# Expert weights in longer runs per partition, with the channels of the gated rows and of the normalised rows regrouped to match

**Profile.** The page is one execution under the profiler, slowest core; times in us unless marked ns, Lnnn a source line. Parts: engine busy times, 40 slices in busy tenths (PEclk is TensorE's granted clock), DMA queues, the critical chain, the costliest instruction groups (busy, mean ns, idle before and its releaser), DMA issues. The chain is left out here.

```text
span 2434.2 us, 37009 instructions
## 1 busy us (share of the span) xinstructions
PE 1922.7 (79%) x12206; PEld 1175.1 (48%) x12207; DVE 849.6 (35%) x2087; ACT 382.8 (16%) x961; POOL 159.1 (7%) x210
## 2 busy tenths in 40 slices
PE   5999998499899988960877777777777777778771
PEld 4455488377567874450434444444343443434430
DVE  2211210477445772136222222222232322233225
ACT  1100000177444661110000000000000000000002
POOL 0200000123111110002000000000000000000003
PEclk8999999599796999975988888888898888989885
DMA  6845100235545532044799999999999999999976
GB/s 222 289 158 170 69 18 17 58 80 166 155 115 139 138 102 93 0 152 165 286 381 385 381 386 379 343 371 374 341 326 368 369 378 366 330 324 335 365 287 216
DMA packets 256129, 583.96 MB, mean 240 GB/s; under 512 B 19388, under 2 KB 48164, under 8 KB 256036
## 3 DMA queue, kind: packets, MB, share of 16 engines
q1 hardware_dynamic: 219144, 483.59, 57.3%
q0 software_dynamic: 16416, 60.89, 6.8%
q10 hardware_dynamic: 20480, 38.29, 4.9%
HBM read 518.95 MB, written 63.77 MB: 239 GB/s over the span
## 5 line engine op out<-in xcount | busy, mean ns | idle before, releaser
L1181 PE MATMUL bank<-wd,act_t 128*64 128x512 f32 x880 | 277.3, 787 | 28.9 <-ACT act_t L1214 14.2
L1146 PE MATMUL bank<-ident,xe 128*128 128x128 f32 x292 | 65.2, 372 | 284.9 <-DMA xe<-slots_in 284.9
L1192 DVE TENSOR_TENSOR xe_mid<-bank,gain_half 128x512 f32<-128x512 f32 x55 | 38.0, 692 | 638.0 <-PE bank L1146 638.0
L350 PE MATMUL bank<-x,win 128*128 128x512 f32 x480 | 209.2, 593 | 1.9 <-ACT x L387 1.9
L1198 ACT ACTIVATE act_h<-bank 128x256 f32<-128x256 f32 (+1 forms) x64 | 26.4, 413 | 1167.4 <-PE bank L1162 473.3
L1162 PE MATMUL bank<-wg,xe_t 128*64 128x256 f32 x1760 | 200.7, 380 | 3.6 <-DMA wu<-in_exp_w_up 2.0
L1162 PE MATMUL bank<-wu,xe_t 128*64 128x256 f32 x1760 | 200.1, 379 | 0.0
L1146 PEld LDWEIGHTS bank<-ident,xe 128*128 128x128 f32 x292 | 44.6, 186 | 298.7 <-DMA xe<-slots_in 298.1
L1181 PEld LDWEIGHTS bank<-wd,act_t 128*64 128x64 f32 x880 | 85.7, 182 | 189.6 <-issue 189.6
L1162 PEld LDWEIGHTS bank<-wg,xe_t 128*64 128x64 f32 x1760 | 138.3, 137 | 80.1 <-issue 34.5
L1162 PEld LDWEIGHTS bank<-wu,xe_t 128*64 128x64 f32 x1760 | 139.9, 137 | 50.1
(11 more groups left out here) (292 smaller groups left out, 2062.4 us busy)
## 6 DMA issues: line engine op xcount, KB each, us to landing
wg<-in_exp_w_gate SPq DMA_DIRECT2D x64, 2048.0 KB, 11.2
wu<-in_exp_w_up SPq DMA_DIRECT2D x64, 2048.0 KB, 16.1
wd<-in_exp_w_down SPq DMA_DIRECT2D x64, 2048.0 KB, 12.7
ada<-in_ada_w SPq DMA_DIRECT2D x24, 1024.0 KB, 6.0
slots_out<-zeros POOLq DMA_DIRECT2D x32, 512.0 KB, 7.3
qk_rows<-xt POOLq DMA_DIRECT2D x28, 512.0 KB, 3.6
xe<-slots_in ACTq DMA_DIRECT2D x110, 128.0 KB, 6.0
slots_out<-oe ACTq DMA_DIRECT2D x110, 128.0 KB, 5.7
```

The source lines that it names most:

```text
L350: mm = pe.matmul(bank[:, 4 + i % 2, :], win[:, k, c0:c0 + P], ht[:, k, half * 512:half * 512 + 512], start=(k == 0), stop=(k == DC - 1))
L1146: mm = pe.transpose(rows_t[:, k * P:(k + 1) * P], xe[buf][:, k * P:(k + 1) * P], ident[:, :])
L1181: mm = pe.matmul(bank[half * HB:(half + 1) * HB, DOWN, :], flat[:, at:at + HB], w, **ends)
```

**Starting point.**

- time, median of 3: 2439.38 us (2437.58 to 2440.52)
- profiled execution, span: 2434.2 us
- TensorE busy: 1922.7 us (79%)
- VectorE busy: 849.6 us (35%)
- ScalarE busy: 382.8 us (16%)
- DMA packets: 256129, 583.96 MB
- w_gate, w_up, w_down loads: 64 each, 2048 KB each; 11.2, 16.1 and 12.7 us from issue to landing

**Computes.**

```python
h = rms_norm(x, norm_moe_g[l]) * (1 + sc_m) + sh_m      # sc_m, sh_m: one value per channel
aff = jax.nn.sigmoid(hf @ router_w)                     # hf: h as (1024, 1024), router_w: (1024, 64)
...                                                     # top 2 experts of one group of 8
def expert_rows(args):
    xb, e = args                                        # rows of one expert
    return (jax.nn.silu(xb @ w_gate[e]) * (xb @ w_up[e])) @ w_down[e]
...                                                     # w_gate, w_up: (1024, 512), w_down: (512, 1024)
x = x + g_m * moe_ffn(h, ...)
return rms_norm(x, norm_final_g)
```

**Patch.** A contraction may take its channels in any order, if both factors take the same one. Before, partition p held rows p, p+128, ... of a weight matrix; a run of w_gate or w_up that is contiguous in HBM was one row of 512 values (2 KB), and one of w_down a row of 1024 values (4 KB). Now partition p holds rows 8p to 8p+7 of w_gate and w_up, one run of 16 KB, and of w_down rows 2q and 2q+1 of each half, two runs of 8 KB. To match this, the normalised rows are written with their channels regrouped by a strided read on VectorE, the router's weights are loaded in the same order, and the gain and shift per channel are turned into that order by a transpose, a store to HBM and a load from it, during the compression stage. The transposes of the gated rows read every second column. The buffers, the number of loads, their bytes and the order of all work in the expert stage stay as they are.

```diff
--- before.py
+++ after.py
@@ -115,6 +115,7 @@
...
     slots_in = dram("slots_in", [IN_ROWS, D])
+    moe_rows = dram("moe_rows", [2, D])
     slots_out = dram("slots_out", [OUT_ROWS, D])
@@ -135,7 +136,8 @@
...
         gain_attn = sb("gain_attn", [P, 8])
-        gain_moe = sb("gain_moe", [P, 8])
+        moe_cols = sb("moe_cols", [P, 2, DC])
+        moe_perm = sb("moe_perm", [P, 2, DC])
         param_cols = sb("param_cols", [P, 72])
@@ -508,8 +510,9 @@
...
                 dve.wait_ge(s_col_ev, columns_before(N_SL))
-                link(dve.tensor_scalar(gain_moe[:, :], mod_cols[:, 32:40], 1.0, None, ALU.add))
-                link(dve.tensor_tensor(gain_moe[:, :], gain_moe[:, :], param_cols[:, 56:64], ALU.mult))
+                link(dve.tensor_copy(moe_cols[:, 0, :], mod_cols[:, 24:32]))
+                link(dve.tensor_scalar(moe_cols[:, 1, :], mod_cols[:, 32:40], 1.0, None, ALU.add))
+                link(dve.tensor_tensor(moe_cols[:, 1, :], moe_cols[:, 1, :], param_cols[:, 56:64], ALU.mult))
         proj.close()
@@ -527,6 +530,7 @@
...
         w1 = cp("w1", [P, 32, P])
+        moe_turned = cp("moe_turned", [2 * DC, P])
         pos_rows = cp("pos_rows", [64, HD])
@@ -556,6 +560,9 @@
...
         s_cumst = sem("s_cumst")
+        s_moe_t = sem("s_moe_t")
+        s_moe_st = sem("s_moe_st")
+        s_moe_ld = sem("s_moe_ld")
 
@@ -569,6 +576,11 @@
...
                     sp.dma_start(lam_in[:, i, :], v[0:1, :].to_broadcast([P, 32])).then_inc(s_ld2, 16)
+                sp.wait_ge(s_moe_t, 2)
+                sp.dma_start(moe_rows.rearrange("s (k p) -> (s k) p", p=P), moe_turned[:, :]).then_inc(s_moe_st, 16)
+                sp.wait_ge(s_moe_st, 16)
+                sp.dma_start(moe_perm[:, :, :], moe_rows.rearrange("s (p k) -> p s k", k=DC)).then_inc(s_moe_ld, 16)
+                sp.wait_ge(s_moe_ld, 16)
                 sp.wait_ge(s_cum, 1)
@@ -602,6 +614,7 @@
...
                 pe.transpose(bank[0:64, 0, 0:64], pos_rows[:, :], ident[0:64, 0:64]).then_inc(s_post, 1)
+                pe.transpose(bank[0:2 * DC, 1, 0:P], moe_cols[:, :, :].rearrange("p s k -> p (s k)"), ident[:, :]).then_inc(s_moe_t, 1)
                 pe.wait_ge(s_blk, 1)
@@ -655,6 +668,8 @@
...
                 dve.sem_inc(s_blk, 1)
+                dve.wait_ge(s_moe_t, 1)
+                dve.tensor_copy(moe_turned[:, :], bank[0:2 * DC, 1, 0:P]).then_inc(s_moe_t, 1)
 
@@ -860,9 +875,10 @@
...
         wd = [e_("wd0", [P, FC, D])]
-        gate_v = exp_w_gate[0].rearrange("e (k p) f -> e p k f", p=P)
-        up_v = exp_w_up[0].rearrange("e (k p) f -> e p k f", p=P)
-        down_v = exp_w_down[0].rearrange("e (k p) d -> e p k d", p=P)
+        gate_v = exp_w_gate[0].rearrange("e (p k) f -> e p k f", k=DC)
+        up_v = exp_w_up[0].rearrange("e (p k) f -> e p k f", k=DC)
+        down_v = exp_w_down[0].rearrange("e (h q c) d -> e q h (c d)", h=2, c=2)
+        by_pairs = lambda w: w[:, :, :].rearrange("p (h c) d -> p h (c d)", h=2)
         s_gu = [sem(f"s_gu{i}") for i in range(2)]
@@ -918,13 +934,13 @@
...
             def _(sp):
-                sp.dma_start(rw[:, :, :], router_w.rearrange("(k p) e -> p k e", p=P)).then_inc(s_ld4, 16)
+                sp.dma_start(rw[:, :, :], router_w.rearrange("(p k) e -> p k e", k=DC)).then_inc(s_ld4, 16)
                 sp.dma_start(rb[:, :], router_b.rearrange("(a e) -> a e", a=1).to_broadcast([P, NE])).then_inc(s_ld4, 16)
...
                 sp.dma_start(wu[0][:, :, :], up_v[0]).then_inc(s_gu[0], 16)
-                sp.dma_start(wd[0][:, :, :], down_v[0]).then_inc(s_dn[0], 16)
+                sp.dma_start(by_pairs(wd[0]), down_v[0]).then_inc(s_dn[0], 16)
                 sp.dma_start(wg[1][:, :, :], gate_v[1]).then_inc(s_gu[1], 16)
@@ -980,8 +996,8 @@
...
                     act.wait_ge(s_tr4, n + 1)
-                    act.activation(h2_t[:, k, g * 512:g * 512 + 512], bank[:, 0, :], ACT.Identity, bias=mod_cols[:, 24 + k:25 + k],
-                                   scale=gain_moe[:, k:k + 1]).then_inc(s_h_a, 1)
+                    act.activation(h2_t[:, k, g * 512:g * 512 + 512], bank[:, 0, :], ACT.Identity, bias=moe_perm[:, 0, k:k + 1],
+                                   scale=moe_perm[:, 1, k:k + 1]).then_inc(s_h_a, 1)
                 act.wait_ge(s_log, 1)
@@ -993,15 +1009,16 @@
...
                     link(dve.reciprocal(rs_moe[:, 2, t:t + 1], rs_moe[:, 1, t:t + 1]))
-                    dve.tensor_scalar(xn[:, t, :], x1[:, t, :], rs_moe[:, 2, t:t + 1], None, ALU.mult).then_inc(s_xn4, 1)
+                    dve.tensor_scalar(xn[:, t, :].rearrange("p (k q) -> p k q", k=DC), x1[:, t, :].rearrange("p (q k) -> p k q", k=DC),
+                                      rs_moe[:, 2, t:t + 1], None, ALU.mult).then_inc(s_xn4, 1)
 
...
                     dve.wait_ge(s_tr4, m + 1)
-                    dve.tensor_scalar(h2_t[:, k, g * 512:g * 512 + 512], bank[:, 1, :], gain_moe[:, k:k + 1],
-                                      mod_cols[:, 24 + k:25 + k], ALU.mult, ALU.add).then_inc(s_h_v, 1)
+                    dve.tensor_scalar(h2_t[:, k, g * 512:g * 512 + 512], bank[:, 1, :], moe_perm[:, 1, k:k + 1],
+                                      moe_perm[:, 0, k:k + 1], ALU.mult, ALU.add).then_inc(s_h_v, 1)
 
@@ -1165,7 +1182,8 @@
...
             for m in range(FC if full else FC // 2):
-                mm = pe.transpose(bank[:, ACT_T, m * P:(m + 1) * P], act_h[buf][:, m * P:(m + 1) * P], ident[:, :])
+                columns = act_h[buf][:, m // 2 * 2 * P:(m // 2 + 1) * 2 * P].rearrange("p (q c) -> p c q", c=2)[:, m % 2, :]
+                mm = pe.transpose(bank[:, ACT_T, m * P:(m + 1) * P], columns, ident[:, :])
             return mm
@@ -1188,7 +1206,7 @@
...
             out_rows = as_rows(xe_t[:, :, :].rearrange("p k t -> p (k t)")[:, 0:DC * n])
-            gain, shift = (gain_moe[:, :], mod_cols[:, 24:32]) if full else (gain_half[:, :], shift_half[:, :])
+            gain, shift = (moe_perm[:, 1, :], moe_perm[:, 0, :]) if full else (gain_half[:, :], shift_half[:, :])
             dve.tensor_tensor(mid_rows, as_rows(rows_t[:, 0:DC * n]), wide_t(gain), ALU.mult).then_inc(s_mid, 1)
@@ -1253,7 +1271,7 @@
...
                     sp.wait_ge(s_down, n + 1)
-                    sp.dma_start(wd[b][:, :, :], down_v[ds(n, 1)].rearrange("a p k d -> p (a k) d")).then_inc(s_dn[b], 16)
+                    sp.dma_start(by_pairs(wd[b]), down_v[ds(n, 1)].rearrange("a p h n -> p (a h) n")).then_inc(s_dn[b], 16)
 
@@ -1373,8 +1391,8 @@
...
                 apart = lambda ap: ap.rearrange("p (h j) -> p h j", h=2)
-                link(dve.tensor_copy(side_by_side(gain_half[:, :]), apart(gain_moe[:, :])))
-                link(dve.tensor_copy(side_by_side(shift_half[:, :]), apart(mod_cols[:, 24:32])))
+                link(dve.tensor_copy(side_by_side(gain_half[:, :]), apart(moe_perm[:, 1, :])))
+                link(dve.tensor_copy(side_by_side(shift_half[:, :]), apart(moe_perm[:, 0, :])))
                 for h in range(2):
@@ -1442,7 +1460,7 @@
...
                             sp.dma_start(wu[0][:, :, :], up_v[ds(e, 1)].rearrange("a p k f -> p (a k) f")).then_inc(s_v_load, 16)
-                            sp.dma_start(wd[0][:, :, :], down_v[ds(e, 1)].rearrange("a p k d -> p (a k) d")).then_inc(s_v_load, 16)
+                            sp.dma_start(by_pairs(wd[0]), down_v[ds(e, 1)].rearrange("a p h n -> p (a h) n")).then_inc(s_v_load, 16)
                             sp.dma_start(xe[0][:, :], slots_in[ds(start, EB), :]).then_inc(s_v_load, 16)
```

**Predicted.** The DMA engines' rate was taken to set the expert loop's pace through the rows' load, with TensorE (139.53 of 180 us) as floor. The sum was 2439 - 56 + 2 = 2385 us, range 2310 to 2480.

**After the run.** New time over old: 1.0277, so slower.

The changed kernel takes 2512.55 us (2502.02 to 2524.03), against 2439.95 us for the kernel before beside it: 1.0277 times as long, with an interval of 1.0228 to 1.0325 (the two medians alone divide to 1.0298). The medians are 73 us apart. The prediction was 2385 us, faster; the range of 2310 to 2480 us does not hold the result.

A forecast was written before the change was run, and what follows sets the result against it.

The forecast's parts named there:

- What the loop waits for: Expert loop: TensorE waits 241.9 us for the next expert's rows and 2.0 us for weights.
- What the long runs save: Expert weight loads: 2048 fewer packets at 14 ns each save 1.8 us of DMA time per expert.
- half of the saving reaches the loop: Expert loop: 0.9 of the 1.8 us per expert comes off the time, 56 us over 62 experts.
- The strongest way to be slower: Rows' load: waits behind a 16 KB weight packet every turn, 1 us later per expert, about 2500 us; slower: chance 0.32.
- The side costs: VectorE's strided reads, strided transposes and the gain and shift detour: some 2 us together, mostly under other work.

**Why the prediction was wrong.**

**What the loop waits for: right.** The prediction said that the expert loop hangs on the load of the next expert's rows, and that TensorE waits for those and hardly ever for weights (241.9 us against 2.0 us). After the change this wait is 376.3 us instead of 284.9 us, and its growth of 91.4 us matches the 88.1 us between the two spans.

**What the long runs save: about right.** Longer contiguous runs mean fewer packets, and the estimate was 14 ns saved per packet and 1.8 us of DMA time per expert. In the packet records a 2 KB packet takes 87 ns, one of 4 KB 162 ns, one of 8 KB 309 ns and one of 16 KB 613 ns. An expert's weights are 2048 x 87 + 512 x 162 ns = 16.3 us on each of 16 engines before, and 256 x 613 + 256 x 309 ns = 14.8 us after: 1.6 us saved by these medians. Summed over all packets of the weights' queue the saving is smaller, 57.3% of 2434.2 us against 52.9% of 2522.3 us, 22317 against 21349 us for 16 engines, which is 0.95 us per expert. The part that does not grow with the bytes is (8 x 87 - 613) / 7 = 12 ns per packet. By the Trainium skill, DMA: Bandwidth & Descriptors, section "Why small descriptors are slow (HBM only)", each packet carries a fixed overhead of about 3 cycles of the engine's internal bus. The records agree that there is a fixed cost; how long such a cycle is, no run here shows.

**That half of the saving reaches the loop: the step that failed.** The prediction took 0.9 us per expert, 56 us in all, off the time, because it held that the DMA engines' rate sets the pace through the rows' load. That is the term that went wrong, in its sign: no kernel with longer packets was faster, and this one lost 73 us. The rows are a short transfer among long ones, and what counts for it is when its last packet comes. With the longer packets, DMA engines idle (the packets' share of their time fell from 1.04 to 0.90 in 1320 to 1500 us), while the last row packet came 7.47 us after the issue instead of 6.43, and its use 1.30 us later. The saving was real and went into idle DMA time.

**The strongest way to be slower: this is what happened.** Slower had a chance of 0.32, and its way was a row packet that waits behind a whole weight packet at every turn, 1 us per expert, about 2500 us; the stated range ended at 2480 and left it out. Measured are 1.04 us per expert to the last row packet and 2512.55 us. That the size came out is in part luck, as the 1 us was not added up: 8 row packets per engine, each behind 613 ns instead of 87 ns at every turn, would be 4.2 us. Most rows do not pay that. Nine tenths of the row packets arrive almost as early as before (5.70 and 5.61 us), and nearly all the loss is in the tail. Long and short waits follow each other, 13.1 us and 5.4 us in one pair. My reading of the alternation, which no run isolates, is that TensorE's long wait delays the issue of new weights, so the next rows meet a nearly empty queue. The trace fits it: between 1180 and 2340 us, loads that took over 10 us met on average 1.2 MB of weights issued and not yet moved, and loads under 7 us met 0.3 MB. The amount alone is not the cause, as the kernel before had 2.2 MB waiting on average and no load over 10 us.

**The main cause of the 73 us.** Each DMA engine alternates between the weights' queue and the rows' queue packet by packet: 66 row packets went beside 80 weight packets of 16 KB in 4 us, and the last row packets of a long wait started 0.70 us apart, a 16 KB weight packet and a row packet. At each turn the rows wait for 613 or 309 ns instead of 87 or 162 ns. The engine that is last with its share of the rows then holds up TensorE, the store and the next load. With the packets put back to 2 KB and 4 KB (w_down's rows and transposes with them), and the channel order, the strided norms and the detour of gain and shift (a transpose, a store to HBM and a load back) kept, the kernel took 2442.85 us, 1.0015 times the kernel before (0.9985 to 1.0044). With 48 of every 64 stored output rows left out, and so 6 of 16 packets per engine in the rows' queue, the changed kernel became 53 us faster and the kernel before 28 us.

By the Trainium skill, DMA: Bandwidth & Descriptors, section "Queues, rings and completion order", an engine goes round its queues and changes only at packet boundaries, with typically 9 to 17 descriptors to a packet. The trace agrees on the turns. It differs on their size: at one record for one record of the profile, the turns among the 16 KB packets hold a single contiguous run each: with several, the last row packets could not follow each other at 0.70 us.

**The side costs: small, as said.** Strided norms, strided transposes and the detour were put at 2 us together. The norms take 2.8 us more, and with the detour and the new channel order they are inside the noise where the packets are short (1.0015). The strided transposes keep TensorE busy for 33.5 us instead of 29.5, just ahead of its wait for the rows, and together with w_down's long packets they cost 0.41%.

**Where in the weights.** Long packets in w_down alone cost 0.41% (2445.6 us), in gate and up alone 1.37% (2466.54 us), in both 2.77%. The rows are issued while w_down is being loaded. The reading, which no run isolates, is that only if they are slowed there does much of their rest fall among the 16 KB packets.

**What to carry to other kernels.**

Before making the runs of a bulk load longer, look at which transfer is waited for. If it is a short one on another queue that shares the engines, every packet of it can cost a turn of the bulk packets, as here, and its user waits for the engine that is last. A high DMA share beside a wait for a small load does not say that more throughput would help: count the small load's packets per engine, multiply by what one bulk packet gets longer, and compare that with the saving. This is a bound and not a forecast: here it is 8 x (613 - 87) ns = 4.2 us per expert, beside a saving of 1.6 us, and the rows were used 1.30 us later.

**What the runs showed that I had not expected.**

- No lengthening of the packets paid. Even 4 KB throughout, where a packet is still only 159 ns (median), gave 2454.68 us, 1.0066 times the kernel before (1.0030 to 1.0102). The tail of the rows' load (nine tenths to the last packet, mean) was 1.18 us, against 0.82 us.
- The rows' load can be nearly complete and still late. In the wait from 1330.91 to 1343.98 us the rows' queue moved 305 packets in 5.5 us and the last 14 in the next 5.5 us.
- The second half of the product with the router's weights, 64 matmuls, took 7.33 us in the profile before and 12.29 us in the one after, at a granted clock of 1.00 and 0.57 of full speed (2.4 GHz). The kernel before with only its stores shortened took 11.86 us for it, at 0.59: 5 us that belong to neither kernel.
